# One plan of small units for all engines: sample columns in the projections' tiles, attention weights transposed on TensorE

## The diff under test

All engines walk one list, `PLAN`, of small units, and the stages and their common ends are gone. Each core's 16 sample frames are columns 1536 to 1551 of the same tensor as its prompt frames, and the frames of a layer are cut into three nearly equal tiles, the last with the sample. The bias table comes from the host in the layout of the scores. Window attention scores with the queries on the partitions, for four pairs of heads at a time (`half`): DVE adds the bias and takes the minimum of the negated scores, ACT takes the exponential with its sum, DVE divides. PE transposes these weights (`tp`) behind the projections that stand in the same step, and multiplies them with the values (`pv`) in the next step. Sigmoids are done through tanh, inverse roots by a power on POOL, and POOL adds up the squares for the next norm. The diagonals of the convolution are made once for a layer and channel block instead of once for each group of tiles. After the last layer x stays on the core for the last norm.

```diff
+TWS = TW + 16
...
+    bias_p = np.zeros((128, 2, 2, 2, 192), np.float32)
+    bp = table[t5_np(np.arange(192)[None, :] - 128 - np.arange(64)[:, None])]
...
+        xw = np.zeros((TWS, D), np.float32)
         lo = max(p0, 0)
+        xw[lo - p0:TW] = x_prompt[b, lo:p0 + TW]
+        xw[TW:] = x_sample[c]
...
+def thirds(t0, parts):
+
+    n = (TW - t0) // 64
+    out = []
+    for i in range(parts):
+        k = n // parts + (1 if i < n % parts else 0)
+        out.append((t0, 64 * k + (16 if i == parts - 1 else 0)))
+        t0 += 64 * k
+    return out
+
+
 def main_tiles(l):
+    return thirds(main_start(l), 3)
...
+def plan(l):
+
+    st = []
+    if l == 0:
+        st += [("norm", 0), ("norm", 1), ("norm", 2), ("key", 0), ("norm", 3), ("vtok", 0), ("norm", 4)]
+        st += [unit(m, 0) for m in (14, 15)] + [("norm", 5)] + [unit(m, 0) for m in (16, 17)] + [("key", 1), ("norm", 6), ("norm", 7)]
+        st += [("vtok", 1), ("norm", 8), ("key", 2)] + [unit(14, 1), ("norm", 9), unit(15, 1), ("norm", 10), unit(16, 1), ("norm", 11)]
+        st += [unit(17, 1), ("norm", "s"), ("vtok", 2), ("vtok", 3), ("key", 3)] + [unit(m, 2) for m in (14, 15, 16, 17)]
+        rest = [unit(m, i) for m in list(range(18, 22)) + list(range(22, 30)) for i in range(3)]
+        for q in range(4):
+            rest.insert(3 + 4 * q, ("msq", q))
+        for q in range(4):
+            rest.insert(22 + 4 * q, ("mem", q, 0))
+        st += rest + [("mk", h) for h in range(4)] + [("mv",)]
+    else:
+        st += [("mk", 0), ("mk", 1), ("rstd", 2), ("mk", 2), ("mk", 3), ("mv",)]
+        st += [("key", 0), ("vtok", 0), ("key", 1), ("key", 2)] + [("vtok", g) for g in range(1, len(value_groups(l)))]
+        st += [unit(m, i) for m in list(range(14, 22)) + list(range(22, 30)) for i in range(3)]
+
+    fill = [x for c in range(4) for i in range(3) for x in (unit(4 + c, i), unit(c, i))]
+    fill += [unit(m, i) for m in list(range(30, 34)) + list(range(34, 38)) for i in range(3)]
+    late = [fill.pop() for _ in range(2)][::-1]
+    n = len(swa_items(l))
+    done = 0
+    for s in range(n + 1):
+        if s < n:
+            st += [("qk", s), ("nrm", s)]
+        upto = (s + 1) * len(fill) // (n + 1)
+        st += fill[done:upto]
+        done = upto
+        if s < n:
+            st.append(("tp", s))
+        if s == n - 1:
+            st.append(("dg", 0))
+        if s >= 1:
+            st.append(("pv", s - 1))
+    st += late
+
+    nb = len(mem_items(l))
+    for u in range(12):
+        c, i = u // 3, u % 3
+        if u < nb:
+            st.append(("mqk", u))
+        if 1 <= u <= nb:
+            st.append(("mpv", u - 1))
+        if u == 11:
+            st.append(("lna", 0))
+        st.append(("conv", c, i))
+        if u < nb:
+            st.append(("mnrm", u))
+        if i == 0 and c < 3:
+            st.append(("dg", c + 1))
+        if u < nb:
+            st.append(("mtp", u))
+    if nb == 12:
+        st.append(("mpv", 11))
+    g = [[unit(8 + c, i) for c in range(4)] for i in range(3)]
+    st += [("lnb", 0)] + g[0][:2] + [("lna", 1)] + g[0][2:] + [("pw", 0), ("lnb", 1)]
+    st += g[1][:2] + [("lna", 2)] + g[1][2:] + [("pw", 1), ("lnb", 2)] + g[2] + [("pw", 2)]
+
+    for k, (m, i) in enumerate(out_units()):
+        st.append(("out", m, i))
+        if l + 1 < L:
+            if (m, i) == (13, 1):
+                st.append(("rstd", 0))
+            if (m, i) == (13, 2):
+                st.append(("rstd", 1))
+            if k in (24, 28, 32, 36):
+                st.append(("mem", (k - 24) // 4, l + 1))
+    if l + 1 == L:
+        st += [("fin", i) for i in range(3)] + [("y", m) for m in range(KC)]
+    return st
+
+
+PLAN = [(l,) + s for l in range(L) for s in plan(l)]
...
         @block.gpsimd
...
+                if kind == "out" and s[2] > 0:
+                    m, t = s[2], s[3]
+                    t0, n = main_tiles(l)[t]
+                    a0 = t0 - main_start(l)
+                    r = add_no[(l, m, t)]
+                    e.wait_ge(xo_got, xo_no[(l, m, t)] + 1)
+                    if m > 1:
+                        e.wait_ge(sq_add, add_no[(l, m - 1, t)] + 1)
+                    e.tensor_tensor(out=acc(l)[:, a0:a0 + n], in0=acc(l)[:, a0:a0 + n], in1=sqt[r % 2][:, 0:n], op=ALU.add).then_inc(sq_add, 1)
...
         @block.tensor
...
+                elif kind == "in":
+                    m, i = s[2], s[3]
+                    t0, n = tiles_of(l, m)[i]
+                    w = weights(("in", l, m))
+                    if l == 0:
+                        e.wait_ge(norm_done, min((t0 + n + 127) // 128, 13))
+                    else:
+                        e.wait_ge(h_scaled, scaled_tiles(l, t0 + n))
+                    ps = begin(("in", l, m, i))
+                    for kc in range(KC):
+                        mm = e.matmul(ps[:, 0:n], lhsT=w[:, kc * 128:(kc + 1) * 128], rhs=hT[:, kc, t0:t0 + n], start=(kc == 0), stop=(kc == KC - 1))
+                    mm.then_inc(full(("in", l, m, i)), 1)
+                elif kind == "qk":
+                    c, half = swa_items(l)[s[2]]
...
+                    ps = [begin(("qk", l, s[2], kv)) for kv in range(2)]
...
+                        masked = c in (8, 9)
+                        for p in range(2):
+                            for kv in range(2):
+                                lo = kv * 64
+                                g = half * 4 + 2 * p
+                                mm = e.matmul(ps[kv][:, p * 256:p * 256 + 192], lhsT=qT[lo:lo + 64, (c - 2) * 512 + g * 64:(c - 2) * 512 + g * 64 + 128],
+                                              rhs=kT[lo:lo + 64, 64 * (c - 2):64 * (c + 1)], start=True, stop=not masked)
...
+                                if p == 1:
+                                    mm.then_inc(full(("qk", l, s[2], kv)), 1)
+                elif kind == "tp":
+                    no = ATT[("qk", l, s[2])]
+                    c, half = swa_items(l)[s[2]]
+                    e.wait_ge(p_nrm, no + 1)
+                    pT = begin(("t", no))[:, :].bitcast(BF16)
+                    p = pb[no % 3]
...
+                    else:
+                        o = 64 * (c % 2)
+                        for x in range(4):
+                            e.transpose(pT[:, x * 128:(x + 1) * 128], p[:, x, o:o + 128], identb[:])
+                        for x in range(4):
+                            mm = e.transpose(pT[o:o + 64, 512 + x * 128:512 + (x + 1) * 128], p[:, x, 128 - 2 * o:192 - 2 * o], identb[:])
+                    mm.then_inc(full(("t", no)), 1)
...
         @block.scalar
...
+                elif kind == "qk":
+                    no = ATT[("qk", l, s[2])]
+                    c, half = swa_items(l)[s[2]]
+                    if no >= 3:
+                        wait_full(e, ("t", no - 3))
+                    if no >= 2:
+                        e.wait_ge(p_nrm, no - 1)
+                    if s[2] == 0:
...
                         else:
+                            for p in range(2):
+                                x = kv * 2 + p
+                                mm = e.activation(out=pb[no % 3][:, x, 0:193], in_=sx[s[2] % 2][:, x, 0:193], func=AF.Exp, scale=-1.0,
+                                                  bias=nm[no % 2][:, x:x + 1], accum_out=den[no % 2][:, x:x + 1])
+                    mm.then_inc(p_exp, 1)
...
+                    else:
+                        o = swa_keys(l, a)[2]
+                        e.activation(out=x[:, 0:512], in_=ps[:, 0:512], func=AF.Copy)
+                        e.activation(out=x[o:o + 64, 512:1024], in_=ps[o:o + 64, 512:1024], func=AF.Copy).then_inc(freed(key), 1)
...
         @block.vector
...
+                elif kind == "qk":
...
+                        else:
+                            for p in range(2):
+                                y = half * 4 + kv * 2 + p
+                                mm = e.tensor_tensor_reduce(out=x[:, kv * 2 + p, 0:192], in0=ps[:, p * 256:p * 256 + 192], in1=bias[:, y, :], scale=-1.0,
+                                                            scalar=nsink[:, l, y:y + 1], op0=ALU.add, op1=ALU.min,
+                                                            accum_out=nm[no % 2][:, kv * 2 + p:kv * 2 + p + 1])
+                            mm.then_inc(freed(key), 1)
+                elif kind == "nrm":
+                    no = ATT[("qk", l, s[2])]
+                    c = swa_items(l)[s[2]][0]
+                    k, w = (2, 144) if c == "s" else (4, 192)
+                    e.wait_ge(p_exp, exp_count(no))
+                    e.reciprocal(out=rden[no % 2][:, 0:k], in_=den[no % 2][:, 0:k]).then_inc(r_set, 1)
+                    e.wait_ge(r_set, no + 1)
+                    for x in range(k):
+                        p = pb[no % 3][:, x, 0:w]
+                        mm = e.tensor_scalar(out=p, in0=p, scalar1=rden[no % 2][:, x:x + 1], scalar2=0.5, op0=ALU.mult, op1=ALU.mult)
+                    mm.then_inc(p_nrm, 1)
...
```

(272 more changed lines are left out.)

1796 lines of the change are left out of this document (895 added, 901 removed).

## The computation

```python
def mixer_layer(x, ...):
    h = rms_norm(x, norm_g)
    z = h @ w_in                                    # 2048 -> 4864
    a_val, a_glu, a_gate, bq, bk, bv, b_gate, cq, c_gate = jnp.split(z, pts, axis=-1)
    u = a_val * jax.nn.sigmoid(a_glu)
    c = causal_dwconv(concat([conv_left, u]), conv_w, conv_b)        # width 31, 512 channels
    c = jax.nn.silu(layer_norm(c, conv_ln_g, conv_ln_b)) @ w_pw + b_pw
    y_a = c * jax.nn.silu(a_gate)
    y_b = swa(bq, bk, bv) * jax.nn.silu(b_gate)     # 16 query heads x 64, 2 key heads, chunk of 64 sees 192 keys
    y_c = mem_attention(cq, mk, mv) * jax.nn.silu(c_gate)            # 4 heads x 128, 256 memory tokens
    return x + jnp.concatenate([y_a, y_b, y_c], axis=-1) @ w_out
def sink_attention(q, k, v, bias, mask, sinks):
    s = where(mask, q @ k.T * SWA_SCALE + bias, NEG_INF)
    m = jnp.maximum(jnp.max(s, axis=-1, keepdims=True), sink)
    p = jnp.exp(s - m)
    return (p / (jnp.sum(p, axis=-1, keepdims=True) + jnp.exp(sink - m))) @ v
```

## Where the time went without the edit

| what | us |
|---|---|
| time, median of 3 runs (lowest, highest) | 3849.74 (3843.13, 3983.58) |
| the profiled execution's own time | 3847.56 |
| span of its slowest core | 3846.0 |
| PE busy (79% of the span) | 3051.5 |
| ACT busy (32%) | 1231.1 |
| DVE busy (30%) | 1155.2 |
| POOL busy (4%) | 151.9 |
| mean granted clock of that core, share of full speed | 0.845 |
| PE idle in front of L735, all forms | 103.8 |
| HBM read and written, over the span | 393.4 MB |

### Its profile

One profiled execution on the slowest core, in us unless ns is written; L12 is line 12 of the kernel. 1 busy time (PEld: TensorE's weight loads), 2 busy tenths in 40 slices (PEclk: granted clock), 3 DMA queues, 4 the chain that ended last, 5 costly groups with the idle time before them and its releaser, 6 DMA issues.

```text
span 3846.0 us, 51423 instructions; the slowest of 8 cores (3822.9 to 3846.0 us)
## 1 busy us (share of the span) xinstructions
PE 3051.5 (79%) x18030; PEld 1529.6 (40%) x18346; DVE 1155.2 (30%) x2390; ACT 1231.1 (32%) x2310; POOL 151.9 (4%) x289
## 2 busy tenths in 40 slices
PE   9398559988895964998889595598879696698793
PEld 9344235423352532543345352353335353342342
DVE  0512410134434053004443424103433423104314
ACT  0312231355532123126453122314543213226502
POOL 0000000000000000000000000000000000000000
PEclk9999779867897986996699797797779797796896
DMA  3650023211385200421148510241128620431177
GB/s 50 153 88 2 0 47 52 43 17 23 89 203 125 37 2 6 80 50 23 17 97 200 119 24 1 47 66 34 23 47 204 134 38 1 69 66 23 31 195 203
DMA packets 175703, 262.39 MB, mean 68 GB/s; under 512 B 14880, under 2 KB 104800, under 8 KB 174944
## 3 DMA queue, kind: packets, MB, share of 16 engines
q0 software_dynamic: 42832, 134.40, 22.0%
q1 hardware_dynamic: 132624, 124.70, 11.0%
HBM read 339.33 MB, written 54.10 MB: 102 GB/s over the span
## 4 chain that ended last, share of the span: by engine, by line
PE 65%; ACT 11%; DVE 9%; issue 7%; DMA 6%; SPq 1%; ACTq 0%; DVEq 0%; another core or an unknown queue 0%; POOL 0%; POOLq 0%
PE ps L735 36%; PE ps L898 10%; PE ps L786 7%; PE ps L711 3%; DMA xscr<-zt 2%; PE ps L840 2%; PE ps L855 2%; ACT zt L1088 2%; DVE zt L1254 1%; DVE hT L1208 1%; DVE zt L1197 1%; DMA zt<-xscr 1%; ACT zt L1014 1%; ACT zt L1022 1%; PE ps L753 1%
## 5 line engine op out<-in xcount | busy, mean ns | idle before, releaser
L735 PE MATMUL ps<-hT,ring 128*128 128x512 bf16 (+3 forms) x6667 | 1415.2, 361 | 103.8 <-DMA ring<-w_in_r 43.3
L735 PEld LDWEIGHTS ps<-hT,ring 128*128 128x128 bf16 x6848 | 480.8, 99 | 488.6 <-issue 156.9
L898 PE MATMUL ps<-gy,ring 128*128 128x512 bf16 (+3 forms) x2740 | 562.5, 353 | 24.4 <-DVE xs_res L1378 11.2
L738 PE MATMUL ps<-hsT,ring 128*128 128x16 bf16 x2432 | 425.9, 175 | 1.7 <-issue 1.1
L738 PEld LDWEIGHTS ps<-hsT,ring 128*128 128x128 bf16 x2432 | 243.2, 100 | 314.4 <-issue 44.1
L786 PE MATMUL ps<-zt 128*128 128x512 bf16 (+3 forms) x1337 | 268.1, 360 | 56.0 <-DVE zt L1254 54.7
L898 PEld LDWEIGHTS ps<-gy,ring 128*128 128x128 bf16 x2816 | 192.2, 97 | 166.9 <-issue 29.3
L806 PE MATMUL ps<-zt,wpw 128*128 128x256 bf16 (+2 forms) x384 | 70.0, 365 | 188.3 <-ACT zt L1014 188.3
L1254 DVE TENSOR_TENSOR zt<-identb,par 128x3968 bf16<-128x3968 bf16 x44 | 187.5, 4287 | 72.0 <-PE ps L786 72.0
L723 PE MATMUL ps<-zt,onesD 128*128 128x128 bf16 (+1 forms) x528 | 55.1, 288 | 193.0 <-ACT zt L938 193.0
L786 PEld LDWEIGHTS ps<-zt 128*128 128x128 bf16 x1364 | 128.7, 99 | 190.1 <-issue 74.7
(11 more groups left out here) (152 smaller groups left out, 2680.1 us busy)
## 6 DMA issues: line engine op xcount, KB each, us to landing
ring<-w_in_r POOLq DMA_DIRECT2D x152, 512.0 KB, 5.9
ring<-w_out_r POOLq DMA_DIRECT2D x64, 512.0 KB, 6.7
xscr<-zt SPq DMA_DIRECT2D x128, 256.0 KB, 5.8
zt<-xscr SPq DMA_DIRECT2D x96, 256.0 KB, 6.0
ring<-w_mkv_r POOLq DMA_DIRECT2D x32, 512.0 KB, 8.3
zt<-xT SPq DMA_DIRECT2D x12, 1024.0 KB, 8.4
zt<-memT SPq DMA_DIRECT2D x8, 1024.0 KB, 9.1
zt<-xT SPq DMA_DIRECT2D x32, 256.0 KB, 4.6
```

Of the source, the lines that this page charges most:

```text
L735: mm = e.matmul(ps[i][:, 0:n], lhsT=w, rhs=hT[:, kc, t0:t0 + n], start=(kc == 0), stop=(kc == KC - 1))
L738: mm = e.matmul(pss[:, 0:16], lhsT=w, rhs=hsT[:, kc, :], start=(kc == 0), stop=(kc == KC - 1))
L898: mm = e.matmul(ps[i][:, 0:n], lhsT=w, rhs=gy[:, kc, t0 - 128:t0 - 128 + n], start=(kc == 0), stop=(kc == KC - 1))
```

## Expected

TensorE was taken to bound the projections and wait elsewhere: 2,630 us of work at mean clock 0.93, plus 180 for transpose waits, some 90 for start and end, 30 for LayerNorm, together 2,930 us; 8 in 10 between 2,750 and 3,130.

## Measured

The changed kernel takes 4,969.99 us (3,843 us for the kernel before; each is the lowest of its runs): 1.29 times the time before, 95% interval 1.288 to 1.295. It is slower, where 2,930 us was forecast.

What follows compares the result with a forecast made beforehand.

Steps and rivals of the forecast that it cites:

- what start, end and LayerNorm cost: At the kernel's start (x arriving, norms on DVE) and end: some 90 us; LayerNorm: 30 us.
- most of the waits behind the norms and LayerNorm would go: Spreading norms, conv diagonals and LayerNorm between projections removes most waits in front of L723 and L806; no separate size given.
- the 96% for faster: Whole kernel: chance 0.96 of being faster by over 2%, 0.02 within 2%, 0.02 slower by over 2%.
- The strongest way to slower: Attention chain twice as long, clock near 0.7 throughout: attention 1,400 us, rest 2,500, total 3,900; slower by over 2% 0.02.
- PE's work at its clock: Projections and convolution 2,050 us, attention and other work 400: 2,450 us at full clock, 2,630 at mean clock 0.93.
- some 80 us for the 16-column matmuls: Folding sample columns into each last tile third gives back about 0.02 us for each of 3,456 small matmuls.
- about 95 for the bias matmuls at the start: Dropping the bias matmuls at the kernel's start saves about 95 us, lying on the path.
- The wait for the transpose: Window attention: 4.5 us DVE and ACT chain over 3.2 us of projection; PE loses 1.2 us per item, 180 us.
- Other waits: PE's idle time beyond the transposes' 180 us: start and end some 90 us, LayerNorm 30 us.

## Afterwards

### Why the prediction was wrong

**The main cause.** The rewrite takes its inverse roots by a power on POOL, and that instruction takes 0.16 us for each column of 128 partitions: 73.4 us for 448 columns, 1,890 us in all. Nearly all of it lies on the path: DVE stood waiting for it for 1,847 us, and PE behind DVE. With the 38 powers taken on ACT instead (logarithm and exponential), and nothing else changed, the kernel took 3,220.9 us instead of 4,970. With LayerNorm's powers alone put into the kernel before, that one went from 3,843 to 4,570.7 us. No run took the power on another engine, so whether the operation or the engine makes it slow isn't shown; an addition on POOL is not slow (1.13 us for 448 columns).

**The step that failed: what start, end and LayerNorm cost.** The prediction gave start and end 90 us and LayerNorm 30, spoke of the start as x arriving and norms on DVE, and said that most of the waits behind the norms and LayerNorm would go. The diff says in plain sight that four kinds of root move to POOL with `ALU.pow`. No term was put on them, not even in the sentence on how the time could come out slower. The profile before couldn't price them: it has no power and no arithmetic on POOL, only DMA issues and memsets. An unpriced instruction on the path of every norm should have widened the range and cut the 96% for faster. The measured price of this omission is 1,749 us. With the powers of the first layer's norms and the memory norm left on POOL and the others on ACT, the kernel took 3,466.5 us; so 246 us are theirs, and 1,503 are LayerNorm's and the later norms'.

**The strongest way to slower named the wrong thing.** For a kernel slower than before the prediction wanted a chain of twice the length in attention and a clock near 0.7 throughout, 3,900 us in all. Its rough size of a slow kernel was passed by 1,070 us, for another reason. The mean clock of a core at the 4,970 us was indeed 0.79, but in attention it was 0.90 to 1.00, and the waits in front of the transposes were 188 us. The low clock stood in the stretches in which PE waited for POOL (0.60). When they went, the mean rose to 0.94 and PE's busy time stayed at 2,648 us (2,644 with them): the low clock followed from the waits and cost next to nothing.

**PE's work at its clock: right.** 2,450 us at full clock and 2,630 at 0.93 were forecast; with the powers on ACT, PE was busy for 2,648 us at 0.94. Before, it was 3,051 us at 0.845. That much the rewrite does bring: without the powers on POOL it is 16% faster than the kernel before. The single gains that the prediction named (some 80 us for the 16-column matmuls, about 95 for the bias matmuls at the start) were not run one by one. The 80 is 69 by its own factors (3,456 times 0.02 us); neither is a term of its sum.

**The wait for the transpose: right, in part by luck.** The prediction said that PE, before it can transpose attention weights, has to wait for a chain on DVE and ACT: 4.5 us over 3.2 us of projection, 180 us in 152 items. A step in the trace shows 4.7 us from scoring to transpose over a projection that ends after 3.7, PE's waits there add up to 187 us, and with the transpose one step later they are gone and the kernel takes 3,005.3 instead of 3,220.9 us. That the length agrees so well is partly chance: the chain has 13 operations, and at the 0.42 us that the prediction took for one they would be 5.5 us and not 4.5. In the trace the four scalings take 0.81 us together, the exponentials start while DVE still has two of its four passes to do, and the handovers between the engines add to it.

**Other waits: too small even without POOL.** 300 us of PE's idle time were forecast (180 for the transposes, 90 for start and end, 30 for LayerNorm); with the powers on ACT it is 3,220.5 - 2,647.7 = 573. LayerNorm's wait is 88 us and not 30; PE is idle for 101 of the first 200 us and for 35 of the last 61, against 90 for both; the rest lies in the memory attention's product with its values, which waits for ACT to copy the transposed weights (41 us), the output projection (38 us) and smaller rows. The waits in front of the norms' sums and behind LayerNorm, 193 and 188 us in the kernel before, are then 69 and 88: shorter, as forecast, but not gone. These 273 us too few, and 18 us more of busy time, are the 291 us by which that kernel stands above the forecast.

### What to carry to other kernels

Read a diff first for every operation that the profile before has no row of, and ask on which engine it runs and who stands behind it: here one such instruction cost 1,749 us, nearly twice the gain of some 920 us that the rest was expected to bring. When a wait names an engine that had little to do, look for what that engine itself was waiting for: in a list that each engine walks in order, one slow link shows up as waits for DVE, ACT and even weight loads. And a low granted clock beside an idle PE says nothing of the cause by itself: compare PE's busy time, which here was the same at a mean clock of 0.79 and of 0.94.

### What the runs showed of the hardware

- POOL's power (`ALU.pow`, f32, exponent broadcast from one column) took 20.7 us for 128 columns, 41.2 for 256, 73.4 for 448, 83.9 for 512 and 2.9 for 16. Put into the kernel before, it took 21.1 us for 128 columns, 42.0 for 256 and 2.9 for 16. An addition of 448 columns on the same engine took 1.13 us. On ACT, a logarithm and an exponential of 448 columns took 0.58 us each, and 16 of the 38 logarithms had a table load of 1.28 us in front of them.
- An ACT exponential of 193 columns with a sum took 0.448 us, and the instruction that reads the sum 0.187 us; the addition with minimum on DVE took 0.413 us for 192 columns, and its reading 0.082 us. The readings overlap with what stands beside them: in the step shown the exponentials start 0.44 us apart.
